# Weights loaded two units at a time, products in groups of two, and free room shared out by when it is released

## The chip, the cores and the metric

The kernel runs on all 8 cores of one Trainium2 chip, with no traffic between cores. The metric is the device time of the slowest core in microseconds (us).

## The reference, cut to what matters

One decoder layer over 256 tokens with 2048 channels, in float32. A first projection `x @ w_in` feeds two token mixers: MLA attention (16 heads, latents of rank 512) and NSA attention (16 heads in 4 groups, with a compressed branch made by two small MLPs, a selected and a window branch). Both are projected, gated, summed and go through `w_out`; a SwiGLU follows.

```python
proj = rmsnorm(x) @ w_in                      # latents, NSA q/k/v, gates
y_mla = MLA(proj) @ w_proj_mla
y_nsa = NSA(proj) @ w_proj_nsa                # compressed keys: gelu(flat @ cmp_w1) @ cmp_w2
h = x + (sig(g_mla) * y_mla + sig(g_nsa) * y_nsa) @ w_out
out = h + (silu(rmsnorm(h) @ w_ffn_gate) * (rmsnorm(h) @ w_ffn_up)) @ w_ffn_down
```

With 256 tokens there are few rows and many weights: nearly every weight is read once by every core.

## The kernel before, in words

**Split of the work.** Core c takes the 64 tokens of group c // 2 and, in the last projection, half c % 2 of the output columns. Keys and values are made for all 256 tokens on every core; queries, gates and everything behind the attention for the core's own 64.

**Units.** Each projection is a `Tile` of up to 512 output columns, cut into *units* of mostly two chunks of 128 rows. A unit is one transfer from HBM of at most 128 x 1024 float32 (512 KB: 4 KB a partition; 3 KB where a tile is 384 columns wide) and then the products on it. `schedule()` lists 620 units in one order: phase 0 (positions 0 to 215, the first projection, wide key/value units woven with plain query/gate units by `weave`), phase 1 (216 to 301, MLA's second projections woven with the compression MLP), phase 2 (302 to 334, `w_proj_mla` with NSA attention beside it), then `w_proj_nsa`, `w_out` (from 367), gate/up (399 to 574) and down (575 to 619).

**Wide and plain.** Units of the tiles over all tokens (`x`, `ckv`) are split in two parts first: ScalarE copies a rounded part to `whi` (`split_hi`, its copy helper is line 783), VectorE subtracts (`split_lo`, line 1017), and TensorE runs three products (lines 1460 to 1462). All other units are plain: one product (line 1470) straight from the loaded bytes. `whi` is a ring of 5 x 1024 columns; `AHEAD` sets how many positions ahead splits are placed.

**Order.** Everything else (evictions, turns, attention steps) is attached to a position in the list with a delay in positions. Each engine walks its own list.

**Room for loads.** SyncE issues all weight loads in list order (line 771), each after a wait on what held its place before. `ring` gives the `raw` buffer of 8 x 1024 columns to units in turn; from position 277 on, `slots_later` adds 13 more places of 1024 columns (`MORE_COLS`, `MORE_KB`) as memory of finished stages comes free: 2 after the last `fk` unit (position 277), 2 after MLA's last key unit (286), 4 after MLA's last values (303), 3 and 2 after `w2v` (311). Each load has one of 24 semaphores (`loaded`).

Of the kernel before, what the change touches and what calls it, by code (L numbers as in the profile page):

```python
# [23 lines left out]
P = 128  # L24
# [131 lines left out]
class Tile:  # L156


    def __init__(self, lhs, parts, chunks, per_unit, banks, singles=0):
        self.lhs, self.parts, self.chunks, self.banks = lhs, parts, chunks, banks  # L160
        self.plain = plain = lhs not in SPLIT
        self.width = sum(p[2] for p in parts)

        starts = list(range(0, chunks - singles, per_unit)) + list(range(chunks - singles, chunks)) + [chunks]
        self.units = [Step("unit", ("used",) if plain else ("hi", "lo", "used"), tile=self, chunk=c, m=c1 - c, first=c == 0, last=c1 == chunks)
                      for c, c1 in zip(starts, starts[1:])]
        self.last = self.units[-1]
        self.done = None
        self.before = []
# [29 lines left out]
def slots_later(units, places, more):  # L199

    start = more[0][0]
    out = {u: (0, places[u][0], places[u][1] and (places[u][1], "used")) for u in units if u.pos <= start}
    free = list(more)
    for k in range(RAW_COLS // UNIT):
        u = max((u for u in out if out[u][1] < (k + 1) * UNIT and out[u][1] + size(u) > k * UNIT), key=lambda u: u.pos)
        free.append((u.pos, 0, k * UNIT, u, "used"))  # L210
    for u in units[len(out):]:
        slot = min(free, key=lambda f: f[0])
        free.remove(slot)
        out[u] = (slot[1], slot[2], slot[3:])
        free.append((u.pos, *slot[1:3], u, "used"))
    return out


class Schedule:
# [26 lines left out]
    def finish(self, first, units):  # L246
        self.units = units
        parts = []
        for n, u in enumerate(units):
# [3 lines left out]
        more = [(delays.get(step, step.pos), k + 1, c, step, signal)  # L253
                for k, (cols, step, signal) in enumerate(self.more_room) for c in range(0, cols, UNIT)]
        self.raw_place = slots_later(units, ring(units, RAW_COLS), more)
# [63 lines left out]
def schedule():  # L319
# [70 lines left out]
    phase0 = weave(kv_units, own_units[:-COVER]) + own_units[-COVER:]  # L390
# [34 lines left out]
    for p in range(PAIRS):  # L425
# [4 lines left out]
        mla += uk.units + uv.units + uq.units  # L430
# [39 lines left out]
    phase1 = weave(mla, cmp_units[:-TAIL]) + cmp_units[-TAIL:]  # L470
# [21 lines left out]
    for p in range(PAIRS):  # L492
        g, d = p // 2, int(NSA_STEP * p)
        if p % 2 == 0:
            kn_turns[g] = [sc.fill(start, max(d + 2 * br - 2, 2 * br), "turn_kn", ("act", "dve")[br], g=g, br=br, of=k_norms[g]) for br in range(2)]
# [44 lines left out]
    sc.more_room = list(zip(MORE_COLS, (fk_last, mla_uk_last, jobs[PAIRS - 1]["values"], w2v.last, cmp_v), ("used", "used", "valued", "used", "free_dve")))  # L540
# [5 lines left out]
def transfers(sc):  # L546

    out, offset = [], {False: 0, True: 0}
    for u in sc.units:
        mine = u.pos >= sc.first_half_unit  # L550
        out.append((u, mine, offset[mine]))
        offset[mine] += P * size(u)
# [3 lines left out]
def build(nc, A, out):  # L556
    sc = schedule()
    LOADS, _, _ = transfers(sc)
    with ExitStack() as ctx:
# [19 lines left out]
        wlo_ring = at("wlo", [P, RAW_COLS], F32R, raw_off)  # L579
        whi = sb("whi", [P, HI_COLS], F32R)  # L580

# [67 lines left out]

        more_raw = [over(f"more_raw{k}", [P, n], F32, kb) for k, (n, kb) in enumerate(zip(MORE_COLS, MORE_KB))]  # L650
        more_wlo = [over(f"more_wlo{k}", [P, n], F32R, kb) for k, (n, kb) in enumerate(zip(MORE_COLS, MORE_KB))]
        raw, wlo = [raw_ring, *more_raw], [wlo_ring, *more_wlo]
# [3 lines left out]
        g_lat = over("g_lat", [P, 2, RANK], F32, 52)  # L656
        fk = over("fk", [P, FK_CHUNKS, CROWS], F32, 32)
        kT_n = over("kT_n", [HALF, 2, GROUPS, 2, SEQ], F32, 32)
# [6 lines left out]
        xS = over("xS", [P, KD, OWN], F32, 72)  # L665
        om = over("om", [P, HEADS, OWN], F32, 72)
# [11 lines left out]
        g_query = over("g_query", [P, 2, DK], F32, 112)  # L678
# [25 lines left out]
        def raw_of(u, t):  # L704
            k, c0, _ = sc.raw_place[u]
            return t[k][:, c0:c0 + size(u)]

# [45 lines left out]
        def _(sp):  # L753
# [5 lines left out]
            for u, mine, off in LOADS:  # L759
                if u.pos % 2 == 0 and u.pos < 2 * X_PIECES:  # L760
                    x_piece(u.pos // 2)
                if u.pos == CONSTS_AT:
                    for dst, src in consts:
                        sp.dma_start(dst, src).then_inc(const_in, 16)
                before = sc.raw_place[u][2]
                if before:

                    step, signal = before
# [12 lines left out]
        def _(act):  # L781
# [3 lines left out]
            def split_hi(s, u):  # L785
                act.wait_ge(loaded[u.pos % SLOTS], 16 * (u.pos // SLOTS + 1))
# [15 lines left out]
            for s in sc.walk("act"):  # L802
# [145 lines left out]
                elif k == "turn_kn" and s["end"] == "fill_act":  # L948
                    act.wait_ge(sem["filled"], s.past(s, "filled"))
                    copy(kT_n[:, :, s["g"], s["br"], :], fill_keys(s)).then_inc(sem["fill_act"], 1)  # L950
# [59 lines left out]
        def _(dve):  # L1010
# [12 lines left out]
            for s in sc.walk("dve"):  # L1023
# [190 lines left out]
                elif k == "turn_kn" and s["end"] == "fill_dve":  # L1214
                    dve.wait_ge(sem["filled"], s.past(s, "filled"))
                    nc.vector.tensor_copy(kT_n[:, :, s["g"], s["br"], :], fill_keys(s)).then_inc(sem["fill_dve"], 1)
# [221 lines left out]
        def _(pe):  # L1438
# [34 lines left out]
            for s in sc.walk("pe"):  # L1473
# [4 lines left out]
                if k == "unit":  # L1478
# [5 lines left out]
                    if s["tile"].plain:  # L1484
                        pe.wait_ge(loaded[s.pos % SLOTS], 16 * (s.pos // SLOTS + 1))
# [232 lines left out]
```

## Time and profile before

| | us |
|---|---|
| median of 3 runs (lowest, highest) | 1034.57 (1029.6, 1065.58) |
| the profiled execution's own time | 1030.7 |
| its span on the slowest core (core 3) | 1028.9 |
| spans of the 8 cores | 1022.8 to 1028.9 |
| TensorE products busy | 885.5 (86% of the span) |
| VectorE, ScalarE, GpSimd busy | 289.1, 252.9, 113.8 |
| moved by DMA | 314.12 MB, 305 GB/s over the span |

The median and the profiled execution differ by 3.9 us. Sums below are made against the profiled execution. "DMA share" in the tables is the mean busy share of the core's 16 DMA engines; "PEclk" is the granted clock of TensorE as a part of full speed.

### The profile page before, as it was taken

To read this page: it belongs to the slowest core of one execution; us is meant where nothing else is said; L and a number is where in the kernel's file an instruction comes from. 1 tells how busy PE (TensorE), PEld (TensorE's weight loads), DVE (VectorE), ACT (ScalarE), POOL (GpSimd) and SP (SyncE) were. 2 spreads that over 40 slices of the span, in tenths; PEclk is the share of its full clock that TensorE was granted. 3 is DMA by queue.
4 is the path that set the end of the run, shared out by engine and by line. 5 is a ranking of instruction groups with operands and counts; after the bars stand their busy time and mean duration, and the time that the engine had idled before them with its cause. 6 is when DMAs were issued, how large, how long until landed. Compare 5 with 4: busy or idle time off the path is not lost.

```text
span 1028.9 us, 10997 instructions; the slowest of 8 cores (1022.8 to 1028.9 us)
## 1 busy us (share of the span) xinstructions
PE 885.5 (86%) x4110; PEld 411.7 (40%) x4110; DVE 289.1 (28%) x556; ACT 252.9 (25%) x559; POOL 113.8 (11%) x207
## 2 busy tenths in 40 slices
PE   5879999999999989999999999776767767677676
PEld 3546566666665455565544443111111111111111
DVE  5533354343223224455443321211111111111000
ACT  4323233433323233444323221110000000000000
POOL 6700001410000403132200000000000000000000
PEclk9989999999999999999999999999999999999999
DMA  8898899999999998888999999999999999999996
GB/s 263 252 290 275 275 288 267 302 314 318 319 312 326 286 303 258 258 281 260 308 340 313 344 285 333 317 344 321 329 328 319 336 327 332 324 335 322 331 331 248
DMA packets 91664, 314.12 MB, mean 305 GB/s; under 512 B 10335, under 2 KB 10591, under 8 KB 91547
## 3 DMA queue, kind: packets, MB, share of 16 engines
q1 hardware_dynamic: 91531, 312.89, 94.6%
q10 hardware_dynamic: 80, 0.52, 0.2%
q8 instruction: 33, 0.54, 0.2%
q14 instruction: 20, 0.16, 0.1%
HBM read 313.11 MB, written 0.26 MB: 305 GB/s over the span
## 4 chain that ended last, share of the span: by engine, by line
PE 55%; DMA 41%; DVE 1%; ACT 1%; issue 0%; SPq 0%; DVEq 0%; ACTq 0%
DMA more_raw<-w_half 24%; PE ps L1470 23%; DMA raw<-w_half 11%; PE ps L1460 9%; PE ps L1462 7%; PE ps L1461 7%; DMA raw<-w_shared 6%; PE ps L1575 4%; PE ps L1442 3%; PE ps L1610 2%; DVE wlo L1017 1%; ACT whi L783 1%; PE ps L1518 0%; PE ps L1465 0%; SPq L771 0%
## 5 line engine op out<-in xcount | busy, mean ns | idle before, releaser
L1017 DVE TENSOR_TENSOR wlo<-raw,whi 128x1024 fp32r<-128x1024 f32 (+2 forms) x95 | 107.6, 1133 | 214.5 <-ACT whi L783 214.3
L1470 PE MATMUL ps<-more_raw,hS 128*64 128x512 f32 x432 | 121.5, 647 | 53.0 <-DMA more_raw<-w_half 52.4
L783 ACT ACTIVATE whi<-raw 128x1024 fp32r<-128x1024 f32 (+2 forms) x95 | 91.2, 960 | 212.4 <-DMA raw<-w_shared 198.8
L1470 PE MATMUL ps<-raw,xS 128*64 128x512 f32 (+2 forms) x544 | 124.5, 567 | 14.4 <-DVE xT_lo L1033 11.1
L1460 PE MATMUL ps<-whi,xT_hi 128*128 128x384 f32 (+2 forms) x320 | 126.3, 395 | 5.8 <-DVE wlo L1017 5.8
L1462 PE MATMUL ps<-whi,xT_lo 128*128 128x384 f32 (+2 forms) x320 | 117.8, 368 | 0.0
L1461 PE MATMUL ps<-wlo,xT_hi 128*128 128x384 f32 (+2 forms) x320 | 117.7, 368 | 0.0
L783 ACT ACTIVATE tmp<-ps 64x512 f32<-64x512 f32 (+2 forms) x71 | 33.3, 469 | 282.4 <-PE ps L1470 282.0
L1470 PE MATMUL ps<-raw,hS 128*64 128x512 f32 x272 | 73.2, 616 | 30.2 <-DMA raw<-w_half 29.7
L1460 PEld LDWEIGHTS ps<-whi,xT_hi 128*128 128x128 f32 x320 | 61.1, 191 | 68.0 <-issue 42.1
L1470 PEld LDWEIGHTS ps<-more_raw,hS 128*64 128x64 f32 x432 | 23.4, 140 | 146.2 <-DMA more_raw<-w_half 124.2
L1462 PEld LDWEIGHTS ps<-whi,xT_lo 128*128 128x128 f32 x320 | 61.2, 191 | 6.6
L1461 PEld LDWEIGHTS ps<-wlo,xT_hi 128*128 128x128 f32 x320 | 61.4, 192 | 5.1
L1470 PEld LDWEIGHTS ps<-raw,xS 128*64 128x64 f32 x544 | 31.4, 137 | 63.7 <-issue 46.5
L1470 PEld LDWEIGHTS ps<-raw,hS 128*64 128x64 f32 x272 | 13.9, 134 | 85.7 <-DMA raw<-w_half 72.1
L1460 PE MATMUL ps<-whi,ckvT_hi 128*128 128x256 f32 x128 | 38.7, 303 | 5.1 <-DVE wlo L1017 2.9
L1470 PE MATMUL ps<-more_raw,fS 128*64 128x512 f32 x112 | 32.1, 658 | 11.1 <-DMA more_raw<-w_half 10.9
L1284 DVE TENSOR_TENSOR tmp<-ps,tmp 64x512 f32<-64x512 f32 x11 | 7.5, 683 | 120.9 <-ACT tmp L783 120.9
L1277 DVE TENSOR_TENSOR ff_g<-ps,tmp 64x512 f32<-64x512 f32 x11 | 7.5, 683 | 118.2 <-ACT tmp L783 118.2
L1470 PE MATMUL ps<-raw,fk 128*60 128x512 f32 (+1 forms) x192 | 38.2, 504 | 1.2 <-DMA raw<-w_shared 1.2
L1462 PE MATMUL ps<-whi,ckvT_lo 128*128 128x256 f32 x128 | 37.1, 290 | 0.0
L1461 PE MATMUL ps<-wlo,ckvT_hi 128*128 128x256 f32 x120 | 34.9, 291 | 0.0
(236 smaller groups left out, 912.8 us busy)
## 6 DMA issues: line engine op xcount, KB each, us to landing
raw<-w_shared SPq DMA_DIRECT2D x195, 512.0 KB, 6.8
more_raw<-w_half SPq DMA_DIRECT2D x155, 512.0 KB, 19.1
raw<-w_half SPq DMA_DIRECT2D x96, 512.0 KB, 19.3
raw<-w_shared SPq DMA_DIRECT2D x112, 384.0 KB, 6.2
more_raw<-w_shared SPq DMA_DIRECT2D x41, 512.0 KB, 10.1
raw<-w_shared SPq DMA_DIRECT2D x8, 448.0 KB, 6.2
raw<-w_shared SPq DMA_DIRECT2D x8, 432.0 KB, 5.8
x_raw<-xT SPq DMA_DIRECT2D x8, 320.0 KB, 10.8
```

What stands on the lines that cost most here:

```text
L783: return nc.scalar.activation(dst, src, ACT.Copy, **kw)
L1017: nc.vector.tensor_tensor(raw_of(u, wlo), raw_of(u, raw), hi_of(u).bitcast(F32), ALU.subtract).then_inc(sem["lo"], 1)
L1277: nc.vector.tensor_tensor(ff_g[:, s["n"] % 2, :], ps[s["tile"].banks[0]][TOP, :], tmp[TOP, s["tmp"], :], ALU.add).then_inc(sem["free_dve"], 1)
L1284: nc.vector.tensor_tensor(u, ps[s["tile"].banks[0]][TOP, :], u, ALU.add)
L1442: return nc.tensor.transpose(dst, src, ident[0:rows, 0:rows])
L1460: nc.tensor.matmul(dst, x_hi, w_hi, start=first and not (shared and t), stop=False, skip_group_check=shared)
L1461: nc.tensor.matmul(dst, x_hi, w_lo, start=False, stop=False, skip_group_check=shared)
L1462: ins = nc.tensor.matmul(dst, x_lo, w_hi, start=False, stop=last, skip_group_check=shared)
L1470: ins = nc.tensor.matmul(dst, x, w_hi, start=c0 + c < 2, stop=c0 + c >= tile.chunks - 2, skip_group_check=True)
L1575: return nc.tensor.matmul(dst, l, r, skip_group_check=True, **kw)
L1610: return nc.tensor.matmul(dst, l, r, skip_group_check=True, **kw)
```

## The change

- `loads_of` joins two neighbouring units of one tile (next chunks, next position) into one `Load`: 1 MB in rows of 8 KB, or 768 KB in rows of 6 KB. The first 11 positions (`sum(EARLY)`) and single-chunk units stay alone. One wait for the transfer stands before its first unit (`opens`).
- So that neighbours in a tile are neighbours in the list, phases 0 and 1 are woven in groups of two units (`in_groups`, `joined`) instead of single ones.
- `places` replaces `ring` and `slots_later` for loads: rooms are kept in cells of 128 columns, and each load takes the run of cells that is released first.
- The rooms (in units of 1024 columns): `raw` 8; 2 more at 72 KB, free from the start; 3 at 44 KB, free once the x pieces are split, and 3 beside them (32 KB) after the last attention's scores; 4 + 3 at 0 KB as before; 2 + 2 at 116 KB as before; and the 5 of `whi` after MLA's last key unit. 32 in the end instead of 21.
- To make that room, `xS` and `om` move from 72 to 68 KB, the gains `g_lat` and `g_query` to 112 and 116 KB, and `kT_n` holds 3 groups' keys instead of 4 (`KEYS`): the fourth group's turns wait for the scores of the first group's second pair.
- `AHEAD` goes from 5 to 6, `SLOTS` (semaphores of loads) from 24 to 40. Bytes loaded, products, and their sizes stay.

```diff
-MORE_COLS = (2 * UNIT, 2 * UNIT, 4 * UNIT, 3 * UNIT, 2 * UNIT)
-MORE_KB = (48, 116, 0, 16, 124)
-SLOTS = 24
-AHEAD = 5
+CELL = 128
+KEYS = 3
+ROOM_KB = (None, 72, 32, 0, 116)
+LOAD_UNITS = 2
+EARLY = (4, 6)
+SLOTS = 40
+AHEAD = 6
...
+def loads_of(units):
+    out = []
+    for n, u in enumerate(units):
+        v = out[-1][-1] if out else None
+        if v and len(out[-1]) < LOAD_UNITS and v["tile"] is u["tile"] and v["chunk"] + v["m"] == u["chunk"] and n > sum(EARLY) and not u["alone"]:
+            out[-1].append(u)
+        else:
+            out.append([u])
+    return [Load(n, us) for n, us in enumerate(out)]
+
+def places(loads, rooms):
+    cells = [[[pos, None, first] for cols, pos, first in room for _ in range(cols // CELL)] for room in rooms]
+    out, seen, latest = {}, set(), -1
+    for load in loads:
+        n, best = -(-size(load) // CELL), None
+        for k, row in enumerate(cells):
+            for c in range(len(row) - n + 1):
+                free = max(cell[0] for cell in row[c:c + n])
+                edge = (c > 0 and row[c - 1][0] == row[c][0]) + (c + n < len(row) and row[c + n][0] == row[c + n - 1][0])
+                if best is None or (free, edge) < best[:2]:
+                    best = (free, edge, k, c)
+        free, _, k, c = best
...
+        held = [cell[1] for cell in took if cell[1] is not None]
+        if held:
+            u = max(held, key=lambda u: u.pos)
+            if u.pos > latest:
+                waits.append((u, "used"))
+                latest = u.pos
...
+        for cell in took:
+            cell[0], cell[1] = load.units[-1].pos, load.units[-1]
     return out
...
-    phase0 = weave(kv_units, own_units[:-COVER]) + own_units[-COVER:]
+    (kv0, own0), n0 = EARLY, len(own_units) - COVER
+    phase0 = weave(kv_units[:kv0], own_units[:own0])
+    phase0 += joined(weave(in_groups(kv_units[kv0:]), in_groups(own_units[own0:n0]))) + own_units[n0:]
...
-        mla += uk.units + uv.units + uq.units
+        mla += [uk.units, uv.units, uq.units]
...
-    phase1 = weave(mla, cmp_units[:-TAIL]) + cmp_units[-TAIL:]
+    phase1 = joined(weave(mla, in_groups(cmp_units[:-TAIL]))) + cmp_units[-TAIL:]
...
+    x_done = [(x_steps[-1], "x_lo"), (x_steps[-1], "x_total")]
+    sc.rooms = [
+        [(RAW_COLS,)],
+        [(2 * UNIT,)],
+        [(3 * UNIT, (jobs[-1]["scores"], "scored")), (3 * UNIT, *x_done)],
+        [(4 * UNIT, (jobs[PAIRS - 1]["values"], "valued")), (3 * UNIT, (w2v.last, "used"))],
+        [(2 * UNIT, (mla_uk_last, "used")), (2 * UNIT, (cmp_v, "free_dve"))],
+        [(HI_COLS, (mla_uk_last, "used"))],
+    ]
...
-                src = A["w_half" if mine else "w_shared"][off:off + P * size(u)].rearrange("(p n) -> p n", p=P)
-                sp.dma_start(raw_of(u, raw), src).then_inc(loaded[u.pos % SLOTS], 16)
+                src = A["w_half" if mine else "w_shared"][off:off + P * size(load)].rearrange("(p n) -> p n", p=P)
+                sp.dma_start(load_dst(load), src).then_inc(loaded[load.n % SLOTS], 16)
...
-                act.wait_ge(loaded[u.pos % SLOTS], 16 * (u.pos // SLOTS + 1))
+                if u["opens"]:
+                    act.wait_ge(loaded[u["load"].n % SLOTS], 16 * (u["load"].n // SLOTS + 1))
...
+                    if s["old"]:
+                        act.wait_ge(sem["scored"], s.past(s["old"]["scores"], "scored"))
+                    copy(kT_n[:, s["g"] % KEYS, :, s["br"], :], fill_keys(s)).then_inc(sem["fill_act"], 1)
```

## Rows read from the trace of the kernel before

**Rows 1.** The page: busy time of each engine, and shares of the chain by engine.
```profile
PE 885.5 (86%) x4110; PEld 411.7 (40%) x4110; DVE 289.1 (28%) x556; ACT 252.9 (25%) x559; POOL 113.8 (11%) x207
...
PE 55%; DMA 41%; DVE 1%; ACT 1%; issue 0%; SPq 0%; DVEq 0%; ACTq 0%
```

**Rows 2.** Busy time by stretch: stretch, length, engines' busy us, PEclk, DMA share, GB/s.
```profile
0.00:75.00 75.00, 53.96 (x212) 32.32 (x213) 36.69 (x57) 28.20 (x53) 38.67 (x43) 0.93 0.92 271
75.00:200.00 125.00, 125.00 (x598) 81.51 (x597) 50.56 (x93) 43.66 (x74) 12.25 (x23) 1.00 0.92 277
200.00:345.00 145.00, 144.11 (x671) 88.44 (x670) 46.45 (x56) 50.17 (x84) 14.29 (x28) 1.00 1.00 319
345.00:400.00 55.00, 47.97 (x259) 26.49 (x259) 17.98 (x32) 17.37 (x39) 18.14 (x25) 0.94 0.90 282
400.00:475.00 75.00, 74.49 (x487) 46.81 (x484) 39.11 (x93) 31.61 (x93) 18.18 (x52) 1.00 0.80 260
...
475.00:590.00 115.00, 114.15 (x601) 55.75 (x600) 45.43 (x136) 38.44 (x121) 11.70 (x36) 1.00 0.99 323
590.00:605.00 15.00, 15.00 (x76) 6.91 (x77) 5.08 (x18) 5.98 (x20) 0.00 (x0) 1.00 0.86 260
605.00:640.00 35.00, 35.00 (x179) 14.53 (x180) 5.54 (x8) 4.92 (x11) 0.00 (x0) 1.00 1.00 324
...
640.00:1021.00 381.00, 272.92 (x1036) 58.25 (x1032) 40.90 (x66) 31.93 (x65) 0.55 (x1) 0.97 1.00 329
```

**Rows 3.** Load issues on SyncE's queue and time to landing, 400 to 475 us.
```profile
L771 SPq DMA_DIRECT2D raw<-w_shared x40: 327/328/989, 400.3 to 472.6; - x40
...
DMA to landing us min/median/max: 3.8/5.5/7.1
```

**Rows 4.** The same for 660 to 1000 us.
```profile
L771 SPq DMA_DIRECT2D more_raw<-w_half x131: 628/1325/5009, 659.1 to 996.5; - x131
...
DMA to landing us min/median/max: 17.4/19.2/21.9
```

**Rows 5.** Busy time from 660 to 1000 us on core 0, then on core 7.
```profile
660.00:1000.00 340.00, 236.93 (x908) 48.84 (x907) 36.80 (x58) 28.89 (x55) 0.55 (x1) 0.99 1.00 330
...
660.00:1000.00 340.00, 236.77 (x900) 48.11 (x896) 36.32 (x58) 28.35 (x54) 0.55 (x1) 0.98 1.00 329
```

**Rows 6.** The chain that ended last: start us, us, what.
```profile
41.77 13.68 DMA raw<-w_shared
...
349.83 1.01 PE ps L1470 x4
...
354.63 7.81 DMA raw<-w_shared
362.46 1.06 ACT whi L783
363.55 1.24 DVE wlo L1017
...
375.23 8.22 DMA raw<-w_shared
...
385.79 0.60 DVEq L1013
```

**Rows 7.** DMA packets: 75 to 200 us, 660 to 1000 us, and the instruction queue (page; packets, MB, share).
```profile
DMA packets 11528, 34.62 MB, mean 277 GB/s; under 512 B 1275, under 2 KB 1275, under 8 KB 11522
...
DMA packets 30645, 111.68 MB, mean 328 GB/s; under 512 B 3406, under 2 KB 3406, under 8 KB 30635
...
q8 instruction: 33, 0.54, 0.2%
```

**Rows 8.** Busy time of two stretches of 25 us.
```profile
50.00:75.00 25.00, 19.34 (x72) 11.56 (x71) 8.30 (x28) 7.09 (x9) 1.64 (x5) 0.80 0.95 293
...
625.00:650.00 25.00, 25.00 (x126) 9.31 (x122) 5.40 (x9) 4.06 (x10) 0.00 (x0) 1.00 1.00 337
```

More of the change, by code:

```diff
@@ L164, in __init__ @@
         starts = list(range(0, chunks - singles, per_unit)) + list(range(chunks - singles, chunks)) + [chunks]
-        self.units = [Step("unit", ("used",) if plain else ("hi", "lo", "used"), tile=self, chunk=c, m=c1 - c, first=c == 0, last=c1 == chunks)
+        self.units = [Step("unit", ("used",) if plain else ("hi", "lo", "used"), tile=self, chunk=c, m=c1 - c, first=c == 0, last=c1 == chunks, alone=c1 - c < per_unit)
                       for c, c1 in zip(starts, starts[1:])]
@@ L196, in ring, with in_groups @@
     return places
[L199 to L215, printed above, removed]
+def in_groups(units, n=LOAD_UNITS):
+    return [units[k:k + n] for k in range(0, len(units), n)]
@@ new lines, in places @@
+def places(loads, rooms):
[10 more added lines that the diff above has]
+        free, _, k, c = best
+        assert free < load.pos, (free, load.pos)
+        took = cells[k][c:c + n]
+        waits = [w for cell in took for w in cell[2] if cell[1] is None and w not in seen]
+        waits = list(dict.fromkeys(waits))
+        seen.update(waits)
+        held = [cell[1] for cell in took if cell[1] is not None]
[4 more added lines that the diff above has]
+                latest = u.pos
+        if load.n >= SLOTS:
+            assert loads[load.n - SLOTS].units[-1].pos <= latest, load.n
+        out[load] = (k, c * CELL, waits)
+        for cell in took:
+            cell[0], cell[1] = load.units[-1].pos, load.units[-1]
@@ L252, in finish @@
         delays = {s: u.pos + delay for u, delay, s, _ in self.extras}
-        more = [(delays.get(step, step.pos), k + 1, c, step, signal)
-                for k, (cols, step, signal) in enumerate(self.more_room) for c in range(0, cols, UNIT)]
-        self.raw_place = slots_later(units, ring(units, RAW_COLS), more)
+        self.loads = loads_of(units)
+        rooms = [[(cols, max([-1] + [delays.get(step, step.pos) for step, _ in first]), first) for cols, *first in room] for room in self.rooms]
+        self.load_place = places(self.loads, rooms)
+        self.raw_place = {}
+        for load in self.loads:
+            k, c, _ = self.load_place[load]
+            for u in load.units:
+                self.raw_place[u] = (k, c)
+                u.about["load"], u.about["opens"] = load, u is load.units[0]
+                c += size(u)
         self.hi_place = ring([u for u in units if not u["tile"].plain], HI_COLS)
@@ L548, in transfers @@
     out, offset = [], {False: 0, True: 0}
[L549 to L552, printed above, removed]
+    for load in sc.loads:
+        mine = load.pos >= sc.first_half_unit
+        out.append((load, mine, offset[mine]))
+        offset[mine] += P * size(load)
     return out, offset[False], offset[True]
@@ L704, in raw_of, with load_dst @@
         def raw_of(u, t):
[L705 removed]
+            k, c0 = sc.raw_place[u]
             return t[k][:, c0:c0 + size(u)]
+        def load_dst(load):
+            k, c0, _ = sc.load_place[load]
+            return raw[k][:, c0:c0 + size(load)]
         def hi_of(u):
```

58 lines of the change are left out of this document (35 added, 23 removed).

## The prediction

> **What bounds the kernel now.** I read the page's busy times and chain first, then the busy time by stretch, then SyncE's queue. TensorE is busy 86% of the span, but the chain that ended last is 55% TensorE and 41% DMA [rows 1]: two limits follow one another. The stretches say where [rows 2]. From 75 to 345 us and from 400 to 640 us TensorE is busy for all but about 2 us: there it sets the pace. From 640 us to the end it is busy 272.92 of 381 us while the 16 DMA engines show a share of 1.00 at 329 GB/s: there only bytes count. All cores are alike: core 0 moves 330 and core 7 329 GB/s at share 1.00 [rows 5].
>
> SyncE's queue shows what each regime means for room. In the 400s a load is issued in 0.33 us and lands after 5.5 us: SyncE waits for room, the transfer engines have little in hand, and their share is 0.80 [rows 2, 3]. Late, an issue takes 1.3 us and a load lands after 19.2 us [rows 4]. A 512 KB load takes 524 KB / 329 GB/s = 1.6 us of the engines, so 19.2 us are 12 loads in flight, of 21 places: SyncE is held by its queue, not by room, and more room is worth nothing there by itself. Room pays only before the point at which DMA becomes the limit: each unit already loaded then is 1.6 us off the end. The last hole in the transfers is at 590 to 605 us (share 0.86) [rows 2]: from there to 1021 us the end is bytes over rate.
>
> **The change, part by part** (against the profiled execution's 1030.7 us; the median of the three runs, 1034.57, is 3.9 us above it).
>
> *A, the start.* TensorE idles 75 − 54 = 21 us in the first 75, one DMA chain of 13.68 us among it [rows 2, 6]. The share there is 0.92, so holes are 6 us; the first units keep their single loads, two more places exist, x and constants stay in the queue ahead. Bounds: 3 us worse (the x pieces and 1 MB loads share a queue) to 4 us better (2 units are 3.2 us). I take 1.
>
> *B, the seam between phase 0 and 1.* The 12 plain units at the end of phase 0 need 1.01 us each in products [rows 6] and 1.6 us each in transfer; eight places of lead run out and TensorE idles 7.0 of 55 us at 345 to 400 [rows 2]. The chain has 7.81 us of DMA, then the split's 1.06 and 1.24 us, and again 8.22 us of DMA with a late VectorE behind it [rows 6]. With 12 to 13 places this run of units is covered by 4 more, 6.4 us. What stays is VectorE's lateness and the splits. Bounds 0 and 7; I take 4.
>
> *C, lead carried into the DMA-bound part.* At 475 us the old kernel has 8 places in use. The new one has 8 + 2 + 3; a pair of full units fits 4 + 1 + 1 times, so 12. A place is free only when the second unit of a pair is done, which costs about one unit: 3 units more, 3 x 1.6 = 5 us. For it the transfers must have had time, and they did: share 0.80 over 75 us is 15 us of holes [rows 2]. Bounds 0 and 8.
>
> *D, holes from 475 to 640 us.* 1% of 115, 14% of 15 and nothing in 35 us: 3.3 us [rows 2]. The new kernel has 20 places after position 286 and over 27 after 311, against 12 and 21, and the lead at 475 us (12) plus what is gained until 600 us stays under that. 3 us; bounds 0 and 4.
>
> *E, the rate with rows of 8 KB.* All transfers from 475 to 1021 us hang on it; A to D take 13 us off, so some 533 us. No row shows a weight load with 8 KB rows. In packets: 75 to 200 us has 10253 packets above 512 B of 3377 B mean in 0.92 x 125 us x 16 engines, 179.5 ns each; 660 to 1000 us has 27239 of 4100 B, 199.7 ns each [rows 2, 7]. The line through them has 28 ps a byte and 85 ns a packet, and gives 314 ns for 8 KB: 417 GB/s, and 533 x (1 − 329/417) = 112 us. That is the far end: it compares stretches with different loads in flight and rests on 20 ns. At the other end nothing in the rate changes, 329 GB/s, 0 us. The nearest row for what the same transfers reach is the best 25 us of 4 KB rows, 337 GB/s at share 1.00 [rows 8]. Between, I take a little over that row, 339: 533 x (1 − 329/339) = 15.7, say 16 us. A drop of the rate has no row for it: bytes are the same and in order.
>
> The share of 1.00 at 330 GB/s on every core [rows 2, 5] may mean engines held up by their own packets or by a memory that gives no more. The Trainium skill speaks against the change here: HBM Reference, section Specifications, has two cores share one stack, effectively about 358 GB/s each, so that the memory side and not the row would bind; by it alone the row length is worth nothing, which is the second rival below. The trace agrees that all cores stand at one rate, 8% under that figure. If rows of 8 KB did reach the page's 358 GB/s, the estimate would be 533 x (1 − 329/358) = 43 us.
>
> *Edits costed at nothing.* Issues: 620 of 0.33 us become some 340; SyncE has time. The one wait per load stands before the pair's first unit; behind it on ScalarE stand other splits that need later data anyway. In a pair of wide units only the first split (1.06 + 1.24 us [rows 6]) can be seen by TensorE, and it lies under the plain pair before it as long as a load is there; without a lead it would show, as at 362 us now. `kT_n` with 3 groups: the fourth group's turn stands 24 positions behind the start, the scores it waits for 9; ScalarE and VectorE wait for nothing. New order in phases 0 and 1: same products; the attention steps keep delays in positions, and cover them as now. The end (last single-chunk loads, eviction, store) is unchanged.
>
> Sum: 1 + 4 + 5 + 3 + 16 = 29, so 1030.7 − 29 = **1002 us**.
>
> **The rivals.**
>
> *Rate unchanged.* The memory is the limit, or the 8 KB rows travel as packets of 4 KB after all (the instruction queue's 0.54 MB in 33 packets show that packets of 16 KB exist [rows 7], so this is not forced). For: one rate on all cores. Against: the rate per packet rises with size in the rows above. Then only A to D count: 1030.7 − 13 = 1018.
>
> *Pairs eat the room.* In the part that TensorE sets, 12 places hold 6 loads that land whole after twice the time and come free whole; the lead in time is no better than now, and the wait at the seam (4 us of transfer) comes twice as large because a pair must land before its first product. Then A and C are 0, B is +4, D is 3, E stays 16: 1030.7 + 4 − 3 − 16 = 1016. For: 5.5 us to landing in a ring of eight; against: 12 of 13 places really usable.
>
> *The clock falls, and the kernel is slower.* From 640 us TensorE works 272.92 of 381 us at a mean clock of 0.97 [rows 2]. Waiting for 1 MB at a time makes the pauses twice as long and half as many; after the long wait at 42 us the clock was 0.80 for 25 us [rows 8]. If the granted clock stayed at half speed (1.2 GHz) for most of the stage, say a mean of 0.62, products would need 272.92 x 0.97 / 0.62 = 427 us, 46 more than the stage has now: 1030.7 − 13 + 46 = 1064. It decides below a mean of 272.92 x 0.97 / 381 = 0.69; above, the transfers hide it. Against: total pause and work stay, and pauses would be about 1 us only.
>
> **How the numbers follow.** Forecast 55% (own range 986 to 1013, for a rate of 350 to 332 GB/s), rate unchanged 28% (1018), pairs eat the room 12% (1016, 1032 if the rate is unchanged too), clock 5% (1064). About 2%, some 20 us, is what a measurement can tell from no change: faster needs 1010 or less. Faster: 0.55 x 0.9 + 0.28 x 0.2 + 0.12 x 0.2 = 0.57. Slower: 0.05, and 0.02 for products that wait in the new order: 0.07. Within 2%: 0.36. Range 978 to 1026: it leaves out the clock, rates above some 355 GB/s, and the doubly bad case.
>
> **What would show it.** E: GB/s at share 1.00 after 640 us, 339 against 329, and the page's count of packets under 8 KB, down to the 4 KB, 6 KB and small ones. B: TensorE's idle time in the 55 us around the seam, 3 instead of 7. C and D: no DMA share under 0.95 after 475 us, and when TensorE first pauses in the last part it has more units behind it than now. A drain of the lead in the 400s, a mean clock under 0.7, or issues of SyncE that wait for one late release with many loads behind it would prove the forecast wrong.

## The result, and the profile after

The changed kernel takes 1021.07 us (median of 4 runs, 1017.37 to 1023.72) against 1033.03 us for the kernel before on the same chip: a ratio of 0.9893, 95% interval 0.9844 to 0.9942. That is some 11 us, where the forecast had 29 from the same point. The time lies inside the range; the size of the change was missed by more than half. The profiled execution took 1023.72 us, its span 1021.9 us on core 2. (Of twelve later executions of this kernel on another chip some took 1010 to 1015 us at a mean clock of 0.985 and most 1023 us or more with one half of the chip at 0.973 or below, so single spans of it are compared with care.)

The page of the changed kernel: busy times, packets, the chain by engine.

```profile
PE 843.7 (83%) x4110; PEld 428.0 (42%) x4110; DVE 286.5 (28%) x556; ACT 248.6 (24%) x559; POOL 112.5 (11%) x207
...
DMA packets 49470, 314.08 MB, mean 307 GB/s; under 512 B 5647, under 2 KB 5903, under 8 KB 19787
...
PE 54%; DMA 42%; DVE 2%; ACT 1%; issue 0%; SPq 0%; DVEq 0%; ACTq 0%
```

Its stretches, to be read beside [rows 2] (stretch, length, busy us of PE, PEld, DVE, ACT, POOL, PEclk, DMA share, GB/s); the last line is the 25 us in which it goes wrong first.

```profile
0.00:75.00 75.00, 45.21 (x168) 27.24 (x169) 29.95 (x32) 23.56 (x47) 37.22 (x43) 0.89 0.82 238
75.00:200.00 125.00, 120.73 (x582) 82.59 (x582) 50.70 (x104) 42.61 (x72) 5.54 (x9) 0.97 0.88 274
200.00:345.00 145.00, 141.65 (x692) 95.93 (x690) 47.72 (x67) 50.33 (x91) 21.59 (x41) 0.99 0.97 319
345.00:400.00 55.00, 49.31 (x276) 27.50 (x272) 17.05 (x29) 16.79 (x39) 18.32 (x25) 1.00 0.96 316
400.00:475.00 75.00, 74.53 (x479) 45.54 (x480) 39.39 (x91) 33.17 (x94) 17.61 (x52) 1.00 0.84 281
475.00:590.00 115.00, 113.57 (x618) 57.45 (x613) 47.83 (x140) 38.74 (x124) 11.69 (x36) 1.00 0.95 314
590.00:605.00 15.00, 15.00 (x74) 7.04 (x73) 4.74 (x14) 5.14 (x17) 0.00 (x0) 1.00 1.02 313
605.00:640.00 35.00, 35.00 (x177) 14.09 (x175) 6.83 (x14) 5.37 (x15) 0.00 (x0) 1.00 1.00 332
640.00:1011.00 371.00, 243.15 (x1040) 69.06 (x1040) 40.91 (x66) 32.31 (x66) 0.55 (x1) 0.99 0.99 336
25.00:50.00 25.00, 17.04 (x67) 9.85 (x65) 11.58 (x10) 6.90 (x15) 18.06 (x17) 0.86 0.56 192
```

Behind 640 us only bytes count, so the whole comparison can be made in bytes: sum stretch times GB/s up to 640 us and see who has less left.

| MB moved by | 75 us | 345 us | 475 us | 640 us |
|---|---|---|---|---|
| before [rows 2] | 20.3 | 101.2 | 136.2 | 188.6 |
| changed | 17.9 | 98.4 | 136.8 | 189.2 |

The changed kernel is 2.4 MB behind at 75 us, gains 3.0 MB from there to 475 us (9 us at 329 GB/s) and nothing from 475 to 640 us (52.4 MB in both). At 640 us it is 0.6 MB ahead, 1.8 us. The other 8 us of its shorter span are the rate: 124.9 MB at 336 GB/s are 372 us, at 329 they would be 380. What lies behind the last stretch of the table is 3 us longer (10.9 against 7.9 us). So in this execution start, places, pairs and order together brought 1.8 us, where the forecast's first four terms had 13.

### The profile page after: what moved, and what is told of

Its sections match the earlier page's. It is cut to its first block, busy times and chain, and to the rows that moved or that the text cites. A ratio compares the mean times of both kernels' runs of the same rounds, so it can differ in the third digit from the quotient of the medians.

```text
span 1021.9 us, 10662 instructions; the slowest of 8 cores (1006.3 to 1021.9 us)
## 1 busy us (share of the span) xinstructions
PE 843.7 (83%) x4110; PEld 428.0 (42%) x4110; DVE 286.5 (28%) x556; ACT 248.6 (24%) x559; POOL 112.5 (11%) x207
## 4 chain that ended last, share of the span: by engine, by line
PE 54%; DMA 42%; DVE 2%; ACT 1%; issue 0%; SPq 0%; DVEq 0%; ACTq 0%
DMA more_raw<-w_half 22%; PE ps L1552 22%; DMA raw<-w_half 10%; PE ps L1542 8%; PE ps L1543 7%; PE ps L1544 7%; DMA more_raw<-w_shared 5%; PE ps L1658 4%; PE ps L1524 3%; DMA whi_raw<-w_half 3%; PE ps L1693 2%; DMA raw<-w_shared 2%; DVE wlo L1096 0%; ACT whi L858 0%; DVE more_wlo L1096 0%; PE ps L1601 0%
## 5 line engine op out<-in xcount | busy, mean ns | idle before, releaser
L1552 PE MATMUL ps<-raw,xS 128*64 128x512 f32 (+2 forms) x356 | 81.3, 579 | 21.9 <-DVE xT_lo L1112 15.5
L1096 DVE TENSOR_TENSOR wlo<-raw,whi 128x1024 fp32r<-128x1024 f32 (+2 forms) x51 | 57.6, 1156 | 88.4 <-ACT whi L858 88.4
L1096 DVE TENSOR_TENSOR more_wlo<-more_raw,whi 128x1024 fp32r<-128x1024 f32 (+2 forms) x45 | 48.7, 1108 | 109.0 <-ACT whi L858 109.0
L858 ACT ACTIVATE whi<-more_raw 128x1024 fp32r<-128x1024 f32 (+2 forms) x45 | 41.4, 956 | 113.3 <-DMA more_raw<-w_shared 113.3
L1543 PE MATMUL ps<-wlo,xT_hi 128*128 128x384 f32 (+2 forms) x184 | 69.0, 375 | 0.0
L858 ACT ACTIVATE whi<-raw 128x1024 fp32r<-128x1024 f32 (+2 forms) x51 | 46.9, 954 | 82.2 <-DMA raw<-w_shared 82.0
L1552 PE MATMUL ps<-raw,hS 128*64 128x512 f32 x160 | 38.7, 604 | 23.6 <-DMA raw<-w_half 22.2
L1543 PE MATMUL ps<-more_wlo,xT_hi 128*128 128x384 f32 (+2 forms) x136 | 49.7, 365 | 0.0
L1552 PE MATMUL ps<-more_raw,xS 128*64 128x512 f32 (+2 forms) x188 | 40.6, 553 | 0.0
L1552 PE MATMUL ps<-whi_raw,hS 128*64 128x512 f32 x104 | 25.2, 604 | 16.6 <-DMA whi_raw<-w_half 16.6
```

The costliest lines, as they stand in the source:

```text
L858: return nc.scalar.activation(dst, src, ACT.Copy, **kw)
L1096: nc.vector.tensor_tensor(raw_of(u, wlo), raw_of(u, raw), hi_of(u).bitcast(F32), ALU.subtract).then_inc(sem["lo"], 1)
L1543: nc.tensor.matmul(dst, x_hi, w_lo, start=False, stop=False, skip_group_check=shared)
L1552: ins = nc.tensor.matmul(dst, x, w_hi, start=c0 + c < 2, stop=c0 + c >= tile.chunks - 2, skip_group_check=True)
```

## Where the first 75 us went

SyncE's longest wait in the first 75 us of the changed kernel (line, waited for: us, times, longest).

```profile
SPq L844 <- POOL x_sq L1413: 20.8, 1, 20.8
```

The chain that ended last in the same stretch (start us, us, what).

```profile
48.84 20.14 DMA more_raw<-w_shared
69.01 1.06 ACT whi L858
```

`places` hands the load of positions 16 and 17 the room at 44 KB, since by its reckoning that is released at position 7, the earliest of all. In positions it is. In time, the release is GpSimd's last sum over the squares of x, and SyncE stands 20.8 us before it with every later load and the constants behind. The share of the DMA engines falls to 0.56 for these 25 us, and TensorE pays from 48.84 us on: 20.14 us for one load. In the first 75 us it idles 29.8 us, where the kernel before idles 21.0 [rows 2].

## The experiments

**1. The wait for the x sums.** Rival theories: the missing 18 us are this wait, or the rate, or loads in pairs that use up the room.

```
late_x_room:       rooms = ... delays.get(step, step.pos) + X_LATE * (step.kind == "x_piece")    # X_LATE = 9
```

The room at 44 KB now counts as released at position 16, so the first loads go elsewhere, and with them the places of later loads; nothing else in the code is changed.

> The changed kernel, but the room at 44 KB is planned as free 9 positions later (16 instead of 7), so that SyncE no longer reaches its wait for the x sums while GpSimd is still at them. Theory 1 (that one wait, 20.8 us on SyncE with all loads and the constants behind it, ate the gain): TensorE's idle time in the first 75 us falls from 30 to about 21 us, all later stages move 8 to 9 us ahead, and the whole takes about 1012 us (ratio to the kernel before 0.98). Theory 2 (pairs of units themselves cost the time in the stretch that TensorE sets): the start improves, but most is lost again by 345 us; 1017 to 1021 us.

1002.28 us against 1027.64: ratio 0.9708 (0.9648 to 0.9768). The wait is gone from SyncE's list. The gain over the changed kernel is larger than the 9 us expected.

It was run again, once on another chip and once beside the changed kernel itself.

> The kernel with the later planned x room once more, beside the three others of this call, since chips differ in the clock that they grant in the stretch that TensorE sets. Ratio to the kernel before 0.97 where the clock stays near full speed as in its first run; up to 0.98 on a chip that grants 0.94 on average.

0.9763 (0.974 to 0.9785), 998.96 us.

> The kernel with the later planned x room, as the common reference: ratio 0.971 to 0.976.

0.9766 (0.9748 to 0.9784), 999.02 us.

> The changed kernel itself, on the same chip as the two others of this call. Its ratio to the kernel before was 0.989 on its own chip, that of the later planned x room 0.971 and 0.976 on two others. If the chips are alike, it stands 14 to 19 us above late_x_room_3 here.

0.9955 (0.9915 to 0.9996), 1024.19 us, its lowest 1009.93. Lowest to lowest the wait costs 13.3 us (996.67 for late_x_room_3). The two ratios lie 0.0189 apart, 19 us, but hold executions of the upper level; the smaller figure is used below.

That a different place for the early loads, not the wait, brings the gain was the remaining rival. Two kernels add the wait by hand: the first to the kernel with the late x room, the second to the kernel before.

```
+                    if u.pos == 16:
+                        sp.wait_ge(sem["x_total"], sc.x_sums["of"].at["x_total"])
```

> The kernel with the later planned x room, with SyncE's wait for the x sums put back ahead of the load of position 16; places stay as in that kernel (28 units held ahead in the last part where the changed kernel has 26). If the wait is all that separates the two, it takes what the changed kernel takes. If the other places count too (two units of lead at 1.6 us each), it lies 3 us below the changed kernel and 10 to 14 us above the one without the wait.

0.9976 (0.9939 to 1.0013), lowest 1013.24: with the wait alone put back all is lost again, in the places of late_x_room. So the places did not bring the gain. They had been expected to put this kernel 3 us below the changed one; lowest to lowest it is 3.3 us above it, and why stays open.

> The kernel before with one wait added on SyncE: ahead of the load of position 16 it waits for the x sums of GpSimd (done at about 44 us), nothing else changed. If this wait alone is what the changed kernel lost at its start, TensorE is idle 29 to 30 us in the first 75 instead of 21, and the whole takes 9 to 11 us more than the kernel before (ratio 1.010). If the loss in the changed kernel needs the pairs (fewer, larger loads ahead), it costs 3 us or less here.

1.0103 (1.0084 to 1.0121): 1033.66 against 1023.97 us, 9.7 us for the wait in the kernel before. SyncE's waits and the 25 us behind it, in this kernel:

```profile
SPq L773 <- POOL x_sq L1333: 17.0, 1, 17.0
...
25.00:50.00 25.00, 15.21 (x67) 8.62 (x65) 13.28 (x11) 7.76 (x17) 18.14 (x17) 0.92 0.52 173
```

The same 25 us of late_x_room_3:

```profile
25.00:50.00 25.00, 18.90 (x73) 11.37 (x72) 17.49 (x17) 8.71 (x18) 20.34 (x17) 0.86 0.99 274
```

173 GB/s against 274 here and 259 in the kernel before: while the queue of loads stands for 17 us the transfer engines are half idle, and those bytes are missing at the end.

**2. What the rate hangs on.** Rows of 8 KB, or half as many transfers? `rows_4k` keeps loads of 1 MB but reads them from memory as two blocks of 4 KB rows.

```
-                src = ....rearrange("(p n) -> p n", p=P)
+                src = ....rearrange("(m p n) -> p m n", m=m, p=P)      # m = 2 units
```

> The changed kernel with the same transfers of 1 MB, same rooms and waits, but each transfer made of two blocks with rows of 4 KB (3 KB) instead of one block with rows of 8 KB (6 KB). If the row length sets the rate, the stretch from 660 to 1000 us falls back from 338 to 329 or 330 GB/s and the time rises by some 10 us to 1031. If the number of transfers sets it (half the issues and completions), the rate stays at 338 and the time at 1021 us.

0.9967 (0.9923 to 1.0011), 1026.52 us. Beside it, one transfer for each unit, with the order, rooms and x wait of the changed kernel:

> The changed kernel with its rooms and its products in groups of two, but every unit loaded by its own transfer of at most 512 KB. Both theories expect 329 or 330 GB/s from 660 to 1000 us, so 10 us more there. Theory 1 (the wait for x ate the gain, pairs cost nothing): stages up to 600 us stand where they stand in the changed kernel, 1030 us in all. Theory 2 (pairs cost): the pauses of TensorE at 134 and 230 us (7.7 us together) vanish, 1023 us.

0.9824 (0.9747 to 0.9901), 1014.99 us. From 660 to 960 us, the changed kernel (its busy line, then its packets):

```profile
660.00:960.00 300.00, 189.48 (x808) 52.99 (x810) 35.43 (x56) 28.28 (x54) 0.55 (x1) 0.99 1.00 337
...
DMA packets 13884, 101.17 MB, mean 337 GB/s; under 512 B 1541, under 2 KB 1541, under 8 KB 1541
```

rows_4k:

```profile
660.00:960.00 300.00, 194.00 (x826) 54.33 (x827) 35.42 (x56) 29.16 (x58) 0.55 (x1) 0.99 1.00 332
...
DMA packets 25838, 99.69 MB, mean 332 GB/s; under 512 B 1520, under 2 KB 1520, under 8 KB 25830
```

single_loads:

```profile
660.00:960.00 300.00, 210.19 (x805) 43.09 (x804) 33.37 (x52) 26.75 (x49) 0.55 (x1) 0.99 1.00 332
```

The same transfers of 1 MB with rows of 4 KB stand at the rate of single loads. It is the row, not the number of transfers. In packets: 4800 us of the 16 engines (300 us each), times the queue's share of 99.8 and 99.6%, for 24310 packets of 4 KB are 197 ns each, for 12334 packets of 8 KB 388 ns each; two of 4 KB take 7 ns more than one of 8 KB. Four units a transfer, in rows of 16 KB from position 367 on, push this further:

> The kernel with the later planned x room, and four units per transfer (2 MB, rows of 16 KB) from position 367 on. If each packet costs a fixed 9 ns beside its bytes (from 332 GB/s at 4 KB and 339.5 at 8 KB), 16 KB give 343 GB/s and 3 to 4 us are gained late; the rooms hold only 20 units ahead in loads of four instead of 28, which takes back about as much at the change from TensorE to DMA: 1002 us. If 339 GB/s is the memory's limit, the rate stays and the time is 1005 us.

0.9901 (0.9874 to 0.9929), 1028.6 us, on a chip where every kernel ran at a lower clock.

```profile
660.00:960.00 300.00, 217.08 (x874) 70.06 (x870) 39.55 (x64) 30.95 (x63) 0.55 (x1) 0.91 1.00 345
```

345 GB/s, in the expected direction. What it is worth in time no run shows. The kernel with 8 KB rows on the same chip, single_then_pairs, took 1018.38 us, but it also loads single units up to position 302 where this one loads pairs, and that alone is worth 11.5 to 13.6 us (part 3).

What 8 KB rows are worth in time comes from two kernels on that same chip, both with the late x room, the order in groups and single loads to position 302; they differ only behind it, in single loads (`len(out[-1]) < 1`) or pairs (`n > 302`).

> The kernel with the later planned x room, and one transfer per unit throughout. Against the one above it lacks 8 KB rows only where bytes count: 332 instead of 339 GB/s over the last 390 us is 8 us more, 1006 to 1007 us. If the rate of long rows were worth nothing, both would take the same.

0.9895 (0.9875 to 0.9914), 1028.08 us, 332 GB/s from 660 to 960 us.

> The kernel with the later planned x room (1002.3 us), but one transfer per unit up to position 302 and pairs only behind it. Theory: in the stretch that TensorE sets, a pair asked for 9 positions ahead comes whole or not at all, and TensorE pauses 7 us between 75 and 345 us; single transfers in the same rooms stand 12 positions ahead. So these pauses fall to 3 us or less, 338 to 340 GB/s stay after 660 us, and the time is about 998 us (ratio 0.967). Rival: the pauses come from the splits of two wide units in a row, not from the transfers; then nothing changes, 1002 us.

0.981 (0.9793 to 0.9826), 1018.38 us, 340 GB/s. Rows of 8 KB are worth 9.7 us.

**3. Loads in pairs where TensorE sets the pace.** single_loads is 11.5 us faster than rows_4k: the same row length, x wait, order and rooms, only pairs or single units. The second comparison is with 8 KB rows behind:

> Single transfers up to position 302, pairs behind, once more beside the kernel of pairs throughout. TensorE had no pause between 75 and 345 us in its first run. If the pauses of pairs (7 us) reach the end, it is 4 to 6 us faster than late_x_room_2 at equal clocks; if the lead in the rooms covers them, they take the same within 2 us.

0.963 (0.961 to 0.9649), 985.35 us, against 998.96 us for late_x_room_2 beside it on the same chip: 13.6 us. The trace shows what a pair does. The chain in the changed kernel around 140 us:

```profile
134.15 0.25 PE ps L1544
...
134.42 7.74 DMA more_raw<-w_shared
...
142.18 0.96 ACT whi L858
...
143.16 2.10 DVE more_wlo L1096 x2
145.26 1.34 DVE lat_kv L1151 x2
...
146.64 1.12 PE ps L1524 x4
```

and all of TensorE's waits of that kernel from 75 to 345 us:

```profile
PE ps L1524 <- DVE lat_kv L1151: 4.3, 1, 4.3
PE ps L1524 <- DVE lat_q L1154: 3.4, 1, 3.4
```

The last thing that the scaling of the latents (`lat_kv`) needs is made on GpSimd by 138.3 us:

```profile
137.57 0.73 POOL L1386 TENSOR_TENSOR rs_lat<-ms_lat,mhalf 128x2 f32<-128x2 f32 x1 [63.01 <-DVE ms_lat L1146]
```

But VectorE works its list in order. Its last work before is done at 137.5 us; then it stands until 143.16 us before the split of a pair that has landed whole only at 142.16 us. Behind that split waits the scaling, for which all data is there, and behind the scaling TensorE's turns of it. The list of waits names VectorE; the chain names the 1 MB transfer. The Trainium skill calls VectorE strict FIFO (Perfetto Trace Analysis, Tensor Engine Instruction); by that rule the trace agrees: 1.34 us of work that was ready start only after the two splits. So a late load costs not only its own products but everything written behind its split.

Two more kernels show how much room the first half needs. In one the splits stand only 4 positions ahead (AHEAD = 4, with the late x room):

> The kernel with the later planned x room and splits placed 4 positions ahead instead of 6. Theory: TensorE's two pauses (134 and 230 us in the changed kernel) come from VectorE, which stands at the split of a pair that has not landed, with the scaling of the latents queued behind it, for which TensorE's turns wait. With splits placed later these pauses fall from 7 us to 2 or less and the time is 2 to 5 us under late_x_room_2. Rival: splits then come late for the products themselves, waits of line 1543 on VectorE grow, and the time is 3 us or more above it.

0.9737 (0.9713 to 0.976) beside 0.9763: 2.7 us, the intervals overlap. Both the theory and its rival came true by half. On core 3 from 75 to 345 us TensorE waits 1.6 us behind the scaling of latents, where late_x_room_2 has 6.6, but now 5.2 us for splits themselves; it is idle 7.2 us in all against 6.9. In the other the room at 44 KB is released only after the last `fk` unit, so that neither the wait nor the room exists in the first half:

> The changed kernel without the early room of three units at 44 KB: it is given out only after the last unit on fk (about 480 us), so SyncE has no wait for x at all, and 10 units of room remain until then. Theory (each unit loaded ahead at 475 us is 1.6 us off the end, and pairs need the room): start as with the later planned room, more and longer pauses of TensorE up to 345 us, 1008 to 1010 us. Rival (the early room is worth nothing beside the wait it brought): 1002 us.

0.9941 (0.9922 to 0.9961), 1032.8 us on the chip with the lower clock, the slowest of the four kernels run there. TensorE is idle 9.3 us from 75 to 345 us. The nearest kernel there is rows_16k_late, which loads the same pairs up to position 366 and has the three places: idle 2.6 us in that stretch. So the places are needed, only not at position 16; what they are worth in time was not measured at equal rows.

**4. The order in groups of two.** This was costed at nothing. `late_pairs` takes the late x room, the old order and old single loads to position 302, pairs behind; against single_then_pairs it differs only in the order.

> The changed kernel with the later planned room of x, and with pairs only from position 303 on: phases 0 and 1 are woven and loaded unit by unit as in the kernel before, in the new rooms. Theory 1: as good as the kernel with the later room alone, 1012 us. Theory 2: 6 to 8 us better than that, about 1005 us (ratio 0.973), and no DMA wait of TensorE between 75 and 345 us.

0.9756 (0.9689 to 0.9823), 1007.27 us, where single_then_pairs has 0.963: 0.0126, or 13 us. But ratios from late_pairs' chip stand low: late_x_room has 0.9708 there and 0.9763 and 0.9766 in its two other runs. By that common kernel late_pairs is 5.0 us slower than it and single_then_pairs_2 13.6 us faster, which makes 18.6 us, the figure used below. Two more kernels ask whether the order helps without the room, and whether longer groups help more.

```
before_grouped (kernel before):   phase0 += joined(weave(in_groups(kv_units[4:]), in_groups(own_units[6:n0]))) + own_units[n0:]
                                  phase1 = joined(weave(mla, in_groups(cmp_units[:-TAIL]))) + cmp_units[-TAIL:]
groups_of_4 (single_then_pairs):  def in_groups(units, n=4)
```

> The kernel before with only the order of the units changed: the groups of two of the changed kernel in phases 0 and 1; single loads, rooms, AHEAD and places as before. Theory 'the order is a gain by itself': each change between narrow and wide products on TensorE costs about 0.8 us of weight-load idle time, and groups of two halve them; between 75 and 345 us some 1320 products get done instead of 1269, and the run ends 8 to 12 us earlier, ratio 0.988 to 0.992. Rival 'only the rooms carry the remainder': same products in another order cost the same, 0.998 to 1.002. Second rival: two wide units in a row need their splits faster and their data sooner than a lead of 8 places gives, TensorE waits for DMA or VectorE in 75 to 345 us and the run is 0 to 8 us slower, 1.000 to 1.008.

1.0013 (0.9997 to 1.003), 1027.55 against 1027.63 us: no difference.

> The version with single loads to position 302 and pairs behind (and the late x room), with groups of four units in phases 0 and 1 in place of two. Theory 'switches cost': half as many switches again, up to 5 us earlier than single_then_pairs_3 (ratio 0.005 lower), if the splits keep up. Rival: four wide units in a row outrun VectorE's splits (about 2.3 us for a unit against 1.4 to 2 us of products) and the lead in transfers; TensorE waits in 75 to 345 us and it is 0 to 10 us later.

0.982 (0.9804 to 0.9837), 1008.29 us: 20 us slower than groups of two.

> The reference for the two others, on the same chip: single loads to position 302, pairs behind, late x room, groups of two. 0.963 on an undisturbed chip, 0.981 on the chip with the lower clock.

0.9626 (0.961 to 0.9642), 988.35 us.

Why the order does nothing in one kernel and 18.6 us in another shows best over equal work. Up to the last product on `fk` and `fv` each kernel has done the same 2478 products. The kernel before, late_pairs (core 2), before_grouped and single_then_pairs_3 up to there:

```profile
0.00:520.83 520.83, 491.37 (x2478) 300.11 (x2480) 210.34 (x388) 186.87 (x392) 113.24 (x206) 0.98 0.92 288
0.00:513.50 513.50, 489.74 (x2478) 298.82 (x2480) 211.08 (x389) 185.30 (x392) 115.34 (x206) 0.99 0.93 294
0.00:518.50 518.50, 479.01 (x2478) 305.70 (x2480) 212.32 (x389) 186.43 (x392) 119.28 (x206) 0.98 0.93 290
0.00:495.70 495.70, 472.22 (x2478) 302.07 (x2480) 214.96 (x389) 185.67 (x392) 117.11 (x206) 0.99 0.96 307
```

For the same products the new order needs 12.4 us less busy time without the room and 17.5 us less with it. Without the room TensorE stands still for 39.5 instead of 29.5 us, so 10 of the 12.4 us are lost again; with it the idle time is the same (23.8 and 23.5 us), and the whole comes 17.8 us earlier.

The stretches show where. The kernel before has 125.00 and 144.11 us busy for 1269 products [rows 2], 212 ns each. before_grouped:

```profile
75.00:200.00 125.00, 121.19 (x602) 84.09 (x601) 50.23 (x93) 44.15 (x78) 17.91 (x33) 1.00 0.95 284
200.00:345.00 145.00, 135.41 (x648) 89.96 (x646) 44.17 (x54) 49.33 (x79) 10.35 (x17) 0.98 0.94 306
```

late_pairs (core 2):

```profile
75.00:200.00 125.00, 125.00 (x600) 81.21 (x600) 51.14 (x94) 43.58 (x79) 16.41 (x30) 1.00 0.88 284
200.00:345.00 145.00, 143.69 (x672) 88.57 (x670) 44.30 (x54) 48.94 (x79) 12.66 (x21) 1.00 0.98 316
```

single_then_pairs_3:

```profile
75.00:200.00 125.00, 125.00 (x624) 86.81 (x623) 52.01 (x95) 45.37 (x81) 20.22 (x33) 1.00 0.97 303
200.00:345.00 145.00, 143.92 (x710) 92.53 (x710) 49.09 (x59) 53.60 (x86) 21.20 (x25) 1.00 1.00 330
```

groups_of_4:

```profile
75.00:200.00 125.00, 118.66 (x596) 85.54 (x594) 50.10 (x93) 44.02 (x78) 21.12 (x33) 0.99 0.91 280
200.00:345.00 145.00, 134.60 (x663) 92.04 (x660) 46.16 (x56) 50.30 (x81) 7.94 (x18) 0.99 0.97 317
```

A product takes 212 ns of busy time in the old order (211 in late_pairs), 205 in before_grouped, 202 in single_then_pairs_3. (The mix is not quite the same: part of the 65 products more are short turns, so the counts over equal work above are the better measure.) But in before_grouped TensorE stands still for 13.4 us of the 270, in the kernel before for 0.9: the faster order only runs into the end of eight places. It has 189.5 MB by 640 us (stretch times GB/s again, as for all kernels here), the kernel before 188.6. With 12 places single_then_pairs_3 pauses 1.1 us and has 199.7 MB there, late_pairs 193.8: 5.9 MB, 17 us. groups_of_4 is as quick in a product (201 ns) but idle for 16.7 us and has 192.5 MB. The waits of TensorE in before_grouped, 75 to 345 us:

```profile
PE ps L1475 <- DVE wlo L1032: 6.9, 8, 1.5
PE ps L1457 <- DVE lat_q L1090: 4.2, 1, 4.2
PE ps L1457 <- DVE lat_kv L1087: 1.9, 1, 1.9
```

What the order saves can be read where TensorE changes between plain units (weight tiles of 64 columns) and split ones (128 columns). The kernel before around 331 us (start us, us, what):

```profile
330.36 1.08 PE L1470 MATMUL ps<-raw,xS 128*64 128x512 f32 x4
331.37 0.50 PE L1460 MATMUL ps<-whi,xT_hi 128*128 128x512 f32 x1
331.70 0.39 PE L1461 MATMUL ps<-wlo,xT_hi 128*128 128x512 f32 x1
331.94 0.40 PE L1462 MATMUL ps<-whi,xT_lo 128*128 128x512 f32 x1
...
334.05 0.39 PE L1462 MATMUL ps<-whi,xT_lo 128*128 128x512 f32 x1
334.37 1.94 PE L1470 MATMUL ps<-raw,xS 128*64 128x512 f32 x8
336.24 0.50 PE L1460 MATMUL ps<-whi,xT_hi 128*128 128x512 f32 x1
```

From start to start a split product takes 0.23 us. The first one behind a plain unit takes 0.33 us and the last one ahead of it 0.32; four plain products between two changes take 1.01 us, but 0.93 where eight follow one another. So a pass from plain to split and back costs about 0.27 us. The kernel before goes over to split products 96 times in those 2478, before_grouped 60 times: 36 times less, by this estimate 10 us of the 12.4 and 17.5 us measured.

The weight loads alone would mislead here. Their idle time in 75 to 345 us with nothing awaited, kernel before, ahead of a split unit and of plain products:

```profile
PEld ps L1460 <- issue: 38.5, 53, 0.8
PEld ps L1470 <- issue: 37.2, 141, 0.4
```

single_then_pairs_3 (the same lines of code are 1543 and 1553 there):

```profile
PEld ps L1553 <- issue: 48.7, 192, 0.4
PEld ps L1543 <- issue: 20.1, 27, 0.8
```

The gaps of up to 0.8 us ahead of split units are halved, 18 us less, but those ahead of plain products grow by 11.5 us, and weight loads overlap products. That the changes are what the order saves is worked out from these starts and fits the sizes; no run changed a change's price alone, and some 3 to 8 us are not accounted for.

## Point by point

Times here are against the kernel before; minus is faster. From the comparisons above:

| what | forecast | measured |
|---|---|---|
| loads of pairs with 8 KB rows, late | −16 | −9.7 |
| more room, with single loads | −13 (A to D) | −10 |
| order in groups, with that room | 0 | −19 |
| pairs up to position 302 | 0 | +11.5 to +13.6 |
| wait for the x sums | 0 | +9.7 to +13.3 |
| sum | −29 | −12 to −17, directly −11 to −12 |

Room and order together are what single_then_pairs_2 gains (1023.97 − 985.35 = 38.6 us) less the rows' 9.7, 28.9 us; 18.6 of them are the order. (late_pairs by itself gains 1027.64 − 1007.27 = 20.4 us, less 9.7 for the rows 10.7 for the room.)

The number 1002 would have come out without the wait: late_x_room takes 999 to 1002 us. That would have been luck in good part, for the order's 19 us, which no term had, make up for the 12 to 14 us of pairs, which no term had either, and for the 6 us too many in E. In the same way the rival "rate unchanged" stands at 1018, 3 us from the result, with a mechanism that the traces refute.

- **A failed, and it decides the size.** It allowed 3 us worse to 4 us better and took 1 better. The queue of SyncE was named ("x and constants stay in the queue ahead"), but what the early room waits for in time was not looked at. The loads were assumed to go where they wait least; the code sorts by position. By itself the wait costs 9.7 us in the kernel before and 13.3 in the changed one. It is the sign that the forecast had named against itself: issues of SyncE that wait for one late release with many loads behind it.
- **B and C were right in sum (9 us; 3.0 MB from 75 to 475 us), and the bytes came in where they were expected:** 3.5 MB from 345 to 475 us, against 0.4 MB less before. It is the room that brings them: late_pairs, with the room and the old order, has 2.9 MB more there than the kernel before, before_grouped 0.8. B's sign missed: at the seam TensorE idles 5.7 instead of 7.0 us, not 3. **D** was 0, not 3: share 0.95 instead of 0.99 in 475 to 590 us, 1.02 in the hole after it. "No DMA share under 0.95 after 475 us" held only just.
- **E was right in the rate and too large in the time.** 336 to 337 GB/s at share 1.00 on the profiled core (339 to 342 in later runs) against 329, where 339 was taken; packets under 8 KB are down to 19787. The oversized factor is the 533 us: loads cannot run at the full rate before about 605 us, as the share of 0.95 shows, so some 400 us hang on the rate. 400 x (1 − 332/340) = 9.4 us, beside 9.7 measured. The line through two stretches of [rows 7] that gave 85 ns a packet was wrong by ten: 7 ns.
- **Rate unchanged** is refuted: the row length moves it. The bound of the Trainium skill (HBM Reference, Specifications, effectively about 358 GB/s for each core of a pair) was not what bound the kernel at 329; over the 300 us from 660 us on no run got beyond 345, 4% under that figure, so it stays as a ceiling that these runs do not contradict.
- **Pairs eat the room** was half true, with the wrong place. It forecast +4 us at the seam and A and C at nothing; measured are 11.5 and 13.6 us, and the pauses seen run through VectorE's list, not through TensorE's own first product. "In a pair of wide units only the first split can be seen by TensorE" missed that VectorE's other work stands behind it.
- **The clock** did not fall in the last part: 0.99 of full speed from 640 us on, on the 2.4 GHz level. At the start it is 0.86 in 25 to 50 us, but so it is in late_x_room_3, without the wait. With the wait it is then 0.80 in 50 to 75 us, where late_x_room_3 has 1.00; the kernel before has 0.80 there too.
- **"New order: same products"** was the other mis-costed edit. The count is the same, the time is not: 18.6 us, and only where the loads can follow.
- `kT_n` with 3 groups, the issues and the one wait a load were rightly nothing: no wait for `scored` shows, and SPq is 0% of the chain.

The best kernel of the study, single_then_pairs, keeps the rooms and the order, releases the x room in the plan nine positions later and loads in pairs only from position 303: 985.35 and 988.35 us on two chips, 0.963 of the kernel before where the changed kernel has 0.989. On a third, with a lower clock, it has 0.981.

What stays open: why late_room_x_wait is 3.3 us slower than the changed kernel; the part of the order's gain that the changes between weight tiles do not account for; and what rows of 16 KB are worth in time.

## What to carry over

A planner that sorts free room by position ranks releases by a clock that stands still at the start: check, for each early release, the time in the trace at which it comes, because one wait in an in-order queue of loads stops all of them. Make transfers long where bytes are the limit and short where an in-order engine sets the pace, for there a late megabyte holds up all that is written behind its first consumer. A reordering that makes the computing engine faster is worth only what the loads can follow, so try it together with the room, not alone.

## What the runs showed of the hardware

- With all 8 cores streaming, a core gets 328 to 333 GB/s in rows of 4 KB, 337 to 342 in 8 KB and 345 in 16 KB, at a share of 1.00 from 660 to 960 us; the number of transfers has no effect (1 MB transfers with 4 KB rows: 332).
- TensorE pays for a change between 64-column and 128-column weight tiles: a product that takes 0.23 us from start to start takes 0.33 behind such a change and 0.32 ahead of one (kernel before, 330 to 336 us).
- VectorE keeps to its list: work that was ready at 138.3 us ran at 145.26 us, behind the split of a load that landed at 142.16 us.
- Chips differ. On the one that ran single_late_room, its kernels had a mean clock of 0.91 to 0.95 (0.98 to 0.99 on the others), and the kernel that gains 3.7% on two other chips gained 1.9% there.
